# Adding the state-space blocks' entry states in one piece on VectorE at step 47, not spread over steps 39 to 46

## The chip, the cores and the metric

The program runs on the 8 cores of one Trainium2 chip. Every core does the same work on its own share of the tokens. The metric is the device time, in microseconds, of the slowest core. The profile shows one core, core 4, the slowest of the profiled execution.

## The reference

One inference step of a decoder layer with two parallel branches. The state-space branch is the part that the change touches:

```python
def s5_branch(u, h0_re, h0_im, ...):
    bu_re = jnp.einsum('blgc,gpc->blgp', ug, bbar_re)      # and bu_im
    # h[t] = abar * h[t-1] + bu[t], complex, for 64 groups x 64 states
    acum, bcum = lax.associative_scan(complex_affine_combine, (a_seq, bu), axis=1)
    h = acum * h0 + bcum
    y = einsum(h_re, c_re) - einsum(h_im, c_im) + d * u
    ...
def trunk_layer(x, ...):
    u, q, k, v, logf, gate_ssm, gate_att = project_inputs(x, ...)   # rms_norm(x) @ w_in
    y_ssm, y_att = s5_branch(u, ...), attention(q, k, v, logf)
    merged = sigmoid(gate_ssm) * (y_ssm @ w_br_ssm) + sigmoid(gate_att) * (y_att @ w_br_att)
    x = x + merged @ w_out
    return x + (silu(xn @ w_ffn_gate) * (xn @ w_ffn_up)) @ w_ffn_down
```

There are 512 prompt tokens, of which each core finishes 64 (its "own" rows), and 8 sequences with 4 new tokens, one for each core. D_MODEL is 2048.

## The kernel before

**Weights.** All weights stream from memory in units of 128 x 1024 fp32 numbers (512 KB). SyncE issues the loads into a ring of `w_raw` slots. ScalarE rounds each unit to fp32r (`hi_to`, line 393, `w_hi`), VectorE computes the rest (`lo_to`, line 401, `w_lo` = `w_raw` - `w_hi`, in place), and TensorE does three products with the two parts. A slot of `w_hi` is free again when TensorE has used the unit that stood in it: semaphore `s_used`. In the stretch of the change there are two such slots, so the split of unit n+2 waits until TensorE is through with unit n, and TensorE waits for `w_lo` of the unit that it is at (`s_lo`).

**Stages.** First come 48 steps m = 0 to 47 (`for m in range(N_WIN * UW)`), one unit each: 24 tiles i = m // 2 of the products U (i 0 to 7), K (8 to 15) and V (16 to 23), over the window of 516 tokens (line 425). Then 64 units G0 to G63 of the gates (`N_GATES * UD`), own rows only (lines 411 to 415), then the other products, up to the feed-forward layer. G0 and G1 use the same two `w_hi` slots as before; G2 and G3 use slots that lie over the buffer `h_mix`, so their rounding on ScalarE, and whatever else lands in that area, waits for `s_scan` (in `slot_free`).

**The state recurrence.** The 64 own steps of the recurrence are cut into 8 blocks of 8 (`SCAN`). GpSimd runs the recurrence inside all blocks at once (lines 726 to 734), then the 4 new tokens (`advance`, lines 709 to 713), then the state before the own rows (lines 753 to 759), and last, block after block, the state with which each block is entered, `h_in` (lines 771 and 776). Then it raises `s_hcar` to 2 (line 778). After that VectorE multiplies the entry states by the powers of a and adds them: `add_blocks_of_states(j)`, once for each place j = 0 to 7 in a block, over all 8 blocks: four products into `h_mix` (line 1716), two additions (line 1719), a subtraction and an addition (lines 1721 and 1722). When all eight are done it raises `s_scan`. GpSimd waits for `s_scan` to store the last states and to begin gathering cache pages; the products with C (`sum_y`) need it some 54 gate units later.

**Order.** Every engine has one program written out by hand; nothing reorders it. An engine that waits holds all that stands behind it. VectorE's loop over m holds, in this order: (at the last m first `window_tile`, the copy of the finished tile out of PSUM), `lo_to`, `window_tile` after every second step, and among others `add_blocks_of_states(m - MIX_STEP)` for m = 39 to 46 with the wait for `s_hcar` at m = 39, and behind that `copy_v`. TensorE's loop over m has no wait for `s_hcar` or `s_scan`.

Of the kernel before, what the change touches and what calls it, by code (L numbers as in the profile page):

```python
# [32 lines left out]
KD, KH, KF = D_MODEL // P, D_SSM // P, D_FF // P  # L33
# [23 lines left out]
def u_win(m):  # L57

    return m + Q_EACH * min(max(m - Q_FROM, 0), UD)
# [29 lines left out]
BU_STEP = 29  # L89
SCAN = 8  # L90
Z_COL = 300
MIX_STEP = 39
CQ_TILE = 20
XO_TILE = 20
Y_STEP = 54
# [46 lines left out]
def build(nc, a):  # L142
# [215 lines left out]
    s_bu = sem("bu_summed")  # L358
# [36 lines left out]
    def lo_to(eng, last):  # L395

        while lo_done.next <= last:
            n, lo_done.next = lo_done.next, lo_done.next + 1
            s = raw_slot[n]
            eng.wait_ge(s_hi, n + 1)  # L400
            eng.tensor_tensor(w_lo[s][:, :], w_raw[s][:, :], w_hi[hi_slot[n]][:, :].bitcast(F32), ALU.subtract)\  # L401
               .then_inc(s_lo, 1)
# [59 lines left out]
    def two(ap):  # L462
        return ap.rearrange("p (a n) -> p a n", a=2)

    def pair(n):
        return ps[:, 2 * n:2 * n + 2, 0:HT]
# [13 lines left out]
    def rest_of(eng, lo, hi, src, done):  # L480
# [5 lines left out]
    s_hcar = sem("states_in_blocks")  # L486
# [20 lines left out]
    s_uz, s_hin, s_scan, s_st, s_cneg = (sem(n) for n in (  # L507
        "u_spread", "bu_scaled", "own_states_ready", "states_gathered", "c_im_negated"))
# [30 lines left out]
    with nc.Block() as block:  # L539
# [981 lines left out]
        def _(eng):  # L1521
# [132 lines left out]
            def scale_bu(t):  # L1654

                eng.wait_ge(s_bu, t + 1)
                rows = slice(4 * t, 4 * t + 4)
                fr, fi = (f_fac[:, c, rows].unsqueeze(2).broadcast_to([P, 4, OWN]) for c in range(2))
                b_re, b_im = four(4), four(5)
                dve.also(eng.tensor_tensor(hs[:, 0, rows, :], b_re, fr, ALU.mult))  # L1660
                dve.also(eng.tensor_tensor(hs[:, 1, rows, :], b_re, fi, ALU.mult))
                dve.also(eng.tensor_tensor(bu_tmp[:, 0, :, :], b_im, fi, ALU.mult))
                dve(eng, eng.tensor_tensor(bu_tmp[:, 1, :, :], b_im, fr, ALU.mult))
                dve.also(eng.tensor_tensor(hs[:, 0, rows, :], hs[:, 0, rows, :], bu_tmp[:, 0, :, :], ALU.subtract))
                dve(eng, eng.tensor_tensor(hs[:, 1, rows, :], hs[:, 1, rows, :], bu_tmp[:, 1, :, :], ALU.add))
                eng.sem_inc(s_hin, 1)
# [8 lines left out]
            def window_tile(i):  # L1675

                out, last, rs = pair(i % 2), ps[:, 2 * (i % 2) + 1, :], two(rstd[:, :])
                eng.wait_ge(s_used, u_win(UW * i + 1) + 1)
                if i < KK_TILE:
                    t = i - KU_TILE  # L1680
                    if t >= 2:
                        eng.wait_ge(s_utr, t - 1)
                    dve.also(eng.tensor_tensor(u_own[:, t, :], last[:, PAST - HT:HT], rstd[:, PAST:T], ALU.mult))
                    eng.tensor_tensor(two(stage[:, t % 2, :]), out, rs, ALU.mult).then_inc(s_win, 1)
                elif i < KV_TILE:
                    eng.tensor_tensor(two(k_t[:, i - KK_TILE, :]), out, rs, ALU.mult).then_inc(s_win, 1)
                else:
                    h = i - KV_TILE
                    if h >= 2:
                        eng.wait_ge(s_vtr, h - 1)  # L1690
                        eng.wait_ge(s_vout[h % 2], 16 * (h // 2))
                    else:
                        eng.wait_ge(s_ks, HEADS)
                    dve.also(eng.tensor_tensor(v_s[:, h, :], last[:, HT - DEC_SEQ:HT], rstd[:, SEQ:T], ALU.mult))
                    eng.tensor_tensor(two(stage[:, h % 2, :]), out, rs, ALU.mult).then_inc(s_win, 1)
# [13 lines left out]
            def add_blocks_of_states(j):  # L1709


                a_j = [a_low[:, c, :, SCAN - 1 - j].unsqueeze(2).broadcast_to([P, STILES, SCAN]) for c in range(2)]
                at_j = [hs[:, c, :, 0:OWN_P].rearrange("p s (b j) -> p s b j", j=SCAN)[:, :, :, j] for c in range(2)]
                for c in range(2):
                    for f in range(2):
                        dve.also(eng.tensor_tensor(h_mix[:, f, c, :, :], h_in[:, c, :, :], a_j[f], ALU.mult))  # L1716
                dve.settle(eng)
                for c in range(2):
                    dve.also(eng.tensor_tensor(at_j[c], at_j[c], h_mix[:, 0, c, :, :], ALU.add))
                dve.settle(eng)  # L1720
                dve.also(eng.tensor_tensor(at_j[0], at_j[0], h_mix[:, 1, 1, :, :], ALU.subtract))
                dve.also(eng.tensor_tensor(at_j[1], at_j[1], h_mix[:, 1, 0, :, :], ALU.add))
                dve.settle(eng)

            for m in range(N_WIN * UW):
                i, s = divmod(m, UW)
                if m == N_WIN * UW - 1:
                    window_tile(i)
                lo_to(eng, ahead[u_win(m)])
                if m == 1:  # L1730
                    eng.wait_ge(s_root, 1)
# [15 lines left out]
                    times_b(m - TURN_STEP - 1)  # L1747
                if 0 <= m - BU_STEP < KH:
                    scale_bu(m - BU_STEP)
                if 0 <= m - MIX_STEP < SCAN:  # L1750
                    if m == MIX_STEP:
                        eng.wait_ge(s_hcar, 2)
                        eng.wait_ge(s_bu, KH)
                    add_blocks_of_states(m - MIX_STEP)
                    if m == MIX_STEP + SCAN - 1:
                        eng.sem_inc(s_scan, 1)
                t = i - 2 - KU_TILE
                if s == 0 and 0 <= t < KH:
                    eng.wait_ge(s_utr, t + 1)
# [193 lines left out]
            for n in range(N_OUT * UD):  # L1953
                t, j = divmod(n, UD)
# [17 lines left out]
            for n in range(N_FFN * 2 * UD):  # L1972
                t, j = divmod(n, 2 * UD)
# [146 lines left out]
```

## Time and profile before

| what | us |
|---|---|
| median of 3 runs | 1158.81 |
| lowest and highest of them | 1155.96, 1186.43 |
| profiled execution, its own time | 1156.67 |
| its span on core 4, from the first to the last instruction | 1154.8 |
| spans of the 8 cores | 1147.1 to 1154.8 |
| busy: PE (TensorE), DVE (VectorE), ACT (ScalarE), POOL (GpSimd) | 1032.0, 801.0, 603.0, 285.5 |

The profiled execution's own time is 1.9 us more than its span. Lines are those of the kernel before; times of the views count from the span's start. PE is the matmuls, PEld the weight loads of TensorE, and "q" behind an engine (POOLq, SPq) its sequencer, where semaphores are raised and DMAs are issued. PEclk is the granted TensorE clock as a share of 2.4 GHz.

### The profile page before, as it was taken

Reading aid. Unit: us, or ns where it says so; the run is one execution under the profiler, and the core shown is the slowest. Engines: PE = TensorE matmul, PEld = TensorE weight load, DVE = VectorE, ACT = ScalarE, POOL = GpSimd, SP = SyncE. Lnnn points to the kernel's source line nnn. Section 1 sums busy time; section 2 is a strip of 40 time slices with the busy share of each in tenths; the row PEclk is TensorE's granted clock in tenths of the full one; section 3 lists DMA queues with packets and bytes.
Section 4 is the critical chain, followed back from the end, with each engine's and each line's share of the span. In section 5 each row is a group of like instructions: output and inputs, shape, how many; then the busy total and the mean of one; then the engine's idle time right before and its main releaser. Section 6 shows DMA issues by size and latency. Waiting matters only on the chain.

```text
span 1154.8 us, 16075 instructions; the slowest of 8 cores (1147.1 to 1154.8 us)
## 1 busy us (share of the span) xinstructions
PE 1032.0 (89%) x6196; PEld 700.4 (61%) x6196; DVE 801.0 (69%) x985; ACT 603.0 (52%) x722; POOL 285.5 (25%) x617
## 2 busy tenths in 40 slices
PE   4779999999994079899978899899999999999998
PEld 3668999999994077455534455454444444444444
DVE  5685455866840099577565698787878877777776
ACT  4523333441210014576476477867667666666665
POOL 1399088802599802002213000000000000000000
PEclk9989999999998589899989999999999999999999
DMA  9436323014221036999999999999999999999996
GB/s 275 130 114 184 126 73 110 20 55 120 75 92 41 0 104 212 326 271 289 330 320 316 314 329 328 332 321 328 329 324 337 324 329 329 327 331 326 321 337 225
DMA packets 75452, 270.64 MB, mean 234 GB/s; under 512 B 10140, under 2 KB 10308, under 8 KB 74540
## 3 DMA queue, kind: packets, MB, share of 16 engines
q1 hardware_dynamic: 68976, 251.12, 67.2%
q0 software_dynamic: 5248, 18.22, 5.1%
q8 instruction: 49, 0.80, 0.3%
q10 hardware_dynamic: 1152, 0.28, 0.1%
q14 instruction: 27, 0.22, 0.1%
HBM read 268.40 MB, written 1.18 MB: 233 GB/s over the span
## 4 chain that ended last, share of the span: by engine, by line
PE 41%; DMA 31%; DVE 13%; POOL 8%; ACT 3%; issue 3%; SPq 0%; POOLq 0%; DVEq 0%; ACTq 0%
PE ps L425 15%; DMA w_raw<-w_up 15%; DMA w_raw<-w_down 8%; PE ps L415 7%; PE ps L411 6%; PE ps L412 6%; DVE w_lo L401 6%; DMA w_raw<-w_gate 3%; ACT w_hi L393 3%; DMA page<-cache_v,idx 2%; DMA w_raw<-w_glu 2%; POOL hs L730 2%; POOL h_part L726 1%; POOL h_part L727 1%; PE ps L1128 1%
## 5 line engine op out<-in xcount | busy, mean ns | idle before, releaser
L401 DVE TENSOR_TENSOR w_lo<-w_raw,w_hi 128x1024 fp32r<-128x1024 f32 x464 | 566.1, 1231 | 265.6 <-ACT w_hi L393 255.9
L393 ACT ACTIVATE w_hi<-w_raw 128x1024 fp32r<-128x1024 f32 x464 | 488.2, 1058 | 436.5 <-PE ps L425 196.8
L425 PE MATMUL ps<-xn_hi,w_hi 128*128 128x258 f32 x768 | 163.7, 295 | 1.7 <-ACT w_hi L393 1.7
L425 PE MATMUL ps<-xn_lo,w_hi 128*128 128x258 f32 x768 | 158.9, 289 | 0.0
L425 PE MATMUL ps<-xn_hi,w_lo 128*128 128x258 f32 x768 | 102.4, 286 | 48.0 <-DVE w_lo L401 48.0
L411 PE MATMUL ps<-w_hi,x_hi 128*68 128x512 f32 x352 | 140.5, 399 | 4.5 <-ACT w_hi L393 3.9
L412 PE MATMUL ps<-w_hi,x_lo 128*68 128x512 f32 x352 | 138.6, 394 | 0.0
L425 PEld LDWEIGHTS ps<-xn_hi,w_hi 128*128 128x128 f32 x768 | 124.4, 196 | 4.6 <-issue 3.3
L425 PEld LDWEIGHTS ps<-xn_hi,w_lo 128*128 128x128 f32 x768 | 98.0, 193 | 48.2 <-DVE w_lo L401 48.2
L425 PEld LDWEIGHTS ps<-xn_lo,w_hi 128*128 128x128 f32 x768 | 123.3, 196 | 0.0
L415 PE MATMUL ps<-w_lo,x_hi 128*68 128x512 f32 x352 | 115.7, 410 | 6.4 <-DVE w_lo L401 1.5
L415 PEld LDWEIGHTS ps<-w_lo,x_hi 128*68 128x68 f32 x352 | 40.0, 138 | 66.3 <-DVE w_lo L401 56.1
L411 PEld LDWEIGHTS ps<-w_hi,x_hi 128*68 128x68 f32 x352 | 48.5, 138 | 51.1 <-ACT w_hi L393 19.5
L411 PE MATMUL ps<-w_hi,h_hi 128*68 128x512 f32 x176 | 70.2, 399 | 2.3 <-ACT w_hi L393 1.9
L412 PE MATMUL ps<-w_hi,h_lo 128*68 128x512 f32 x176 | 69.2, 393 | 0.0
L412 PEld LDWEIGHTS ps<-w_hi,x_lo 128*68 128x68 f32 x352 | 48.6, 138 | 26.4
L415 PE MATMUL ps<-w_lo,h_hi 128*68 128x512 f32 x176 | 58.0, 410 | 2.9 <-DVE w_lo L401 0.2
L411 PE MATMUL ps<-w_hi,xo_hi 128*68 128x512 f32 x128 | 52.9, 413 | 4.7 <-ACT w_hi L393 2.9
L412 PE MATMUL ps<-w_hi,xo_lo 128*68 128x512 f32 x128 | 51.2, 400 | 0.0
L1716 DVE TENSOR_TENSOR h_mix<-h_in,a_low 128x256 f32<-128x256 f32 x32 | 12.2, 444 | 54.7 <-POOLq L778 54.7
L787 POOL DMA_INDIRECT page<-cache_k,idx x16 | 19.4, 1214 | 90.9 <-PE ps L1312 89.1
L415 PE MATMUL ps<-w_lo,xo_hi 128*68 128x512 f32 x128 | 40.8, 400 | 1.1 <-DVE w_lo L401 0.4
(394 smaller groups left out, 1279.2 us busy)
## 6 DMA issues: line engine op xcount, KB each, us to landing
w_raw<-w_up SPq DMA_DIRECT2D x176, 512.0 KB
w_raw<-w_down SPq DMA_DIRECT2D x88, 512.0 KB
w_raw<-w_gate SPq DMA_DIRECT2D x64, 512.0 KB
w_raw<-w_kvu SPq DMA_DIRECT2D x48, 512.0 KB, 4.4
w_raw<-w_out SPq DMA_DIRECT2D x32, 512.0 KB
w_raw<-w_q SPq DMA_DIRECT2D x16, 512.0 KB, 4.9
w_raw<-w_br_ssm SPq DMA_DIRECT2D x16, 512.0 KB
w_raw<-w_br_att SPq DMA_DIRECT2D x16, 512.0 KB
```

The source lines that it names most:

```text
L393: act.activation(w_hi[hi_slot[n]][:, :], w_raw[s][:, :], ACT.Copy).then_inc(s_hi, 1)
L401: eng.tensor_tensor(w_lo[s][:, :], w_raw[s][:, :], w_hi[hi_slot[n]][:, :].bitcast(F32), ALU.subtract)\
L411: pe.matmul(out, hi(KU * j + kt), whi[:, cols], start=j == 0 and kt == 0, stop=False)
L412: pe.matmul(out, lo(KU * j + kt), whi[:, cols], start=False, stop=False)
L415: mm = pe.matmul(out, hi(KU * j + kt), wlo[:, kt * NT:(kt + 1) * NT], start=False, stop=j == units - 1 and kt == KU - 1)
L425: mm = pe.matmul(ps[:, bank + half, 0:HT], w[:, kt * P:(kt + 1) * P], x[:, s * KW + kt, half * HT:(half + 1) * HT], start=first, stop=last)
L726: step.also(pool.tensor_tensor(h_part[:, 0, c, :, :], own[:, c, :, :, j - 1], ar, ALU.mult))
L727: step.also(pool.tensor_tensor(h_part[:, 1, c, :, :], own[:, c, :, :, j - 1], ai, ALU.mult))
L730: step.also(pool.tensor_tensor(own[:, c, :, :, j], own[:, c, :, :, j], h_part[:, 0, c, :, :], ALU.add))
L787: pool.indirect_dma_start(page[i % CACHE][:, :], None, a["cache_k" if i < N_PAGES else "cache_v"], bass.IndirectOffsetOnAxis(ap=idx[:, i % ...
L1128: mm = pe.matmul(ps[:, 5, m * 16 * BLOCKS:(m + 1) * 16 * BLOCKS], pw_nat[:, w % 2, s, g, :, :].rearrange("p c n -> p (c n)"), u_nat[:, w / ...
L1716: dve.also(eng.tensor_tensor(h_mix[:, f, c, :, :], h_in[:, c, :, :], a_j[f], ALU.mult))
```

## The change

`MIX_STEP` goes. The wait for `s_hcar`, the wait for `s_bu`, the eight calls of `add_blocks_of_states` and the raising of `s_scan` now stand at the last step, m = 47, behind `window_tile(23)` and ahead of that step's `lo_to`. No instruction is added or dropped, and all other engines' programs are the same.

```diff
@@ the loop over m on VectorE @@
                 i, s = divmod(m, UW)
                 if m == N_WIN * UW - 1:
                     window_tile(i)
+                    eng.wait_ge(s_hcar, 2)
+                    eng.wait_ge(s_bu, KH)
+                    for j in range(SCAN):
+                        add_blocks_of_states(j)
+                    eng.sem_inc(s_scan, 1)
                 lo_to(eng, ahead[u_win(m)])
...
                 if 0 <= m - BU_STEP < KH:
                     scale_bu(m - BU_STEP)
-                if 0 <= m - MIX_STEP < SCAN:
-                    if m == MIX_STEP:
-                        eng.wait_ge(s_hcar, 2)
-                        eng.wait_ge(s_bu, KH)
-                    add_blocks_of_states(m - MIX_STEP)
-                    if m == MIX_STEP + SCAN - 1:
-                        eng.sem_inc(s_scan, 1)
```

VectorE at steps 39 and 40, before. `w_lo1_187` is the rest of unit 41, `w_lo2_188` that of unit 42; the first row on `h_mix` is the one that waits for `s_hcar`:

```order
L401 TENSOR_TENSOR w_lo1_187<-w_raw1_173,w_hi1_201 128x1024
L1694 TENSOR_TENSOR v_s_79<-ps,rstd_57 128x4
L1695 TENSOR_TENSOR stage_59<-ps,rstd_57 128x516
L1716 TENSOR_TENSOR h_mix_129<-h_in_71,a_low_91 128x256 x4
L1719 TENSOR_TENSOR hs_83<-hs_83,h_mix_129 128x32x8 x2
L1721 TENSOR_TENSOR hs_83<-hs_83,h_mix_129 128x32x8
L1722 TENSOR_TENSOR hs_83<-hs_83,h_mix_129 128x32x8
L1672 COPY v_nat_101<-ps 128x4x128
L401 TENSOR_TENSOR w_lo2_188<-w_raw2_174,w_hi0_200 128x1024
```

VectorE in the changed kernel, from step 43 (rest of unit 45, then the tile of step 43) to the wait and the first of the eight additions at step 47. `w_lo8_194` is the rest of gate unit G0:

```order
L400 TENSOR_TENSOR w_lo1_187<-w_raw1_173,w_hi1_201 128x1024
L1693 TENSOR_TENSOR v_s_79<-ps,rstd_57 128x4
L1694 TENSOR_TENSOR stage_59<-ps,rstd_57 128x516
L1671 COPY v_nat_101<-ps 128x4x128
L1817 COPY c_row_74<-ps 128x5
L400 TENSOR_TENSOR w_lo2_188<-w_raw2_174,w_hi0_200 128x1024
L400 TENSOR_TENSOR w_lo3_189<-w_raw3_175,w_hi1_201 128x1024
...
L400 TENSOR_TENSOR w_lo8_194<-w_raw8_180,w_hi0_200 128x1024
L1693 TENSOR_TENSOR v_s_79<-ps,rstd_57 128x4
L1694 TENSOR_TENSOR stage_59<-ps,rstd_57 128x516
L1715 TENSOR_TENSOR h_mix_129<-h_in_71,a_low_91 128x256 x4
```

So seven rests (units 42 to 47 and G0) and the tiles of steps 41 to 47 now stand ahead of the wait for `s_hcar`, where only the rest of unit 41 and older ones did. What follows the last of the eight, before:

```order
L1722 TENSOR_TENSOR hs_83<-hs_83,h_mix_129 128x32x8
L1694 TENSOR_TENSOR v_s_79<-ps,rstd_57 128x4
L1695 TENSOR_TENSOR stage_59<-ps,rstd_57 128x516
L401 TENSOR_TENSOR w_lo9_195<-w_raw9_181,w_hi1_201 128x1024
L401 TENSOR_TENSOR w_lo0_186<-w_raw0_172,w_hi4_204 128x1024
```

and in the changed kernel:

```order
L1721 TENSOR_TENSOR hs_83<-hs_83,h_mix_129 128x32x8
L400 TENSOR_TENSOR w_lo9_195<-w_raw9_181,w_hi1_201 128x1024
L400 TENSOR_TENSOR w_lo0_186<-w_raw0_172,w_hi4_204 128x1024
```

The rest of G1 (`w_lo9_195`) is the first work behind the additions in both; the last tile's copy moved from behind them to ahead of them.

## Rows read from the trace of the kernel before

**Rows 1.** Waits of the whole run: engine, line <- releaser: us, times, longest.

```profile
DVE h_mix L1716 <- POOLq L778: 54.7, 1, 54.7
PE ps L425 <- DVE w_lo L401: 48.0, 1, 48.0
```

**Rows 2.** Windows: us, busy of PE, PEld, DVE, ACT, POOL, PEclk, DMA share, GB/s.

```profile
340.00:360.00 20.00, 20.00 (x169) 20.00 (x168) 2.65 (x4) 3.18 (x3) 18.90 (x36) 1.00 0.31 104
360.00:380.00 20.00, 0.48 (x5) 0.27 (x3) 0.00 (x0) 0.00 (x0) 17.81 (x53) 0.60 0.00 0
380.00:400.00 20.00, 0.00 (x0) 0.00 (x0) 0.00 (x0) 0.00 (x0) 17.74 (x79) 0.50 0.00 0
420.00:440.00 20.00, 19.80 (x152) 19.79 (x153) 19.55 (x39) 2.13 (x2) 0.00 (x0) 0.91 0.36 121
...
800.00:900.00 100.00, 96.61 (x391) 47.83 (x389) 79.61 (x71) 68.88 (x71) 0.00 (x0) 1.00 1.00 327
```

**Rows 3.** Timeline of PE: start, us, what, count, idle before and releaser.

```profile
360.08 0.40 PE L425 MATMUL ps<-xn_lo,w_hi 128*128 128x258 f32 x2
408.44 3.68 PE L425 MATMUL ps<-xn_hi,w_lo 128*128 128x258 f32 x16 [47.96 <-DVE w_lo L401]
420.19 1.05 PE L1244 MATMUL ps<-ones,cum_p 8*128 8x2 f32 x8 [2.27 <-DVEq L1817]
421.81 0.57 PE L425 MATMUL ps<-xn_hi,w_hi 128*128 128x258 f32 x2
427.25 2.11 PE L425 MATMUL ps<-xn_hi,w_lo 128*128 128x258 f32 x16
441.25 0.41 PE L425 MATMUL ps<-xn_hi,w_hi 128*128 128x258 f32 x2
445.12 2.10 PE L425 MATMUL ps<-xn_hi,w_lo 128*128 128x258 f32 x16
447.06 0.60 PE L1154 MATMUL ps<-ident,stage 128*128 128x128 f32 x4
449.42 0.45 PE L411 MATMUL ps<-w_hi,xo_hi 128*68 128x512 f32 x1 [1.76 <-DVE stage L1695]
450.86 0.39 PE L411 MATMUL ps<-w_hi,xo_hi 128*68 128x512 f32 x1
```

**Rows 4.** Timeline of DVE.

```profile
345.33 1.23 DVE L401 TENSOR_TENSOR w_lo<-w_raw,w_hi 128x1024 fp32r<-128x1024 f32 x1 [4.57 <-ACT w_hi L393]
401.92 2.27 DVE L1716 TENSOR_TENSOR h_mix<-h_in,a_low 128x256 f32<-128x256 f32 x4 [54.69 <-POOLq L778]
406.56 0.69 DVE L1672 COPY v_nat<-ps 128x512 f32<-128x512 f32 x1
444.48 1.42 DVE L1716 TENSOR_TENSOR h_mix<-h_in,a_low 128x256 f32<-128x256 f32 x4
447.74 0.61 DVE L1722 TENSOR_TENSOR hs<-hs,h_mix 128x256 f32<-128x256 f32 x1
449.28 3.49 DVE L401 TENSOR_TENSOR w_lo<-w_raw,w_hi 128x1024 fp32r<-128x1024 f32 x3
```

**Rows 5.** Timeline of POOL.

```profile
345.40 1.57 POOL L732 TENSOR_TENSOR hs<-hs,h_part 128x128 f32<-128x128 f32 x1
354.70 0.54 POOL L732 TENSOR_TENSOR hs<-hs,h_part 128x128 f32<-128x128 f32 x1
355.81 0.48 POOL L726 TENSOR_TENSOR h_part<-hs,a_bar 128x128 f32<-128x128 f32 x1
359.95 0.48 POOL L726 TENSOR_TENSOR h_part<-hs,a_bar 128x128 f32<-128x128 f32 x1
363.91 0.46 POOL L726 TENSOR_TENSOR h_part<-hs,a_bar 128x128 f32<-128x128 f32 x1
402.04 2.94 POOL L781 TENSOR_SCALAR c_t<-c_t 128x1024 f32<-128x1024 f32 x1 [0.20 <-POOL h_in L776]
```

More of the change, by code:

```diff
@@ L91 @@
 Z_COL = 300
-MIX_STEP = 39
 CQ_TILE = 20
```

## The prediction

> **What bounds the kernel now.** I read the list of waits first, then the windows around its longest entries, then the timelines of the engines that they name. The waits show one that is unlike all others: VectorE stands 54.7 us for a semaphore that GpSimd raises in line 778, and TensorE stands 48.0 us for VectorE's line 401 [rows 1]. The windows show it as a hole: from 360 to 400 us TensorE, VectorE, ScalarE and the DMA queues do nothing, and GpSimd alone works [rows 2]. The timelines show the chain. VectorE ends the tile of step 39 and then waits at the first addition of the entry states until 401.92 [rows 4]. The rest of unit 42 is queued behind that wait, so TensorE, which has done the first two thirds of unit 42 by 360.5, goes on at 408.44 [rows 3]. From there to 447.06 it does the remaining third of unit 42 and units 43 to 47, while VectorE does the eight additions between its splits and is busy 19.55 of 20 us [rows 2, 3]. The last addition ends at 448.35 [rows 4], and `s_scan` is raised.
>
> Behind it the kernel is a stream of weights: DMA share 1.00 at 327 GB/s in a typical 100 us [rows 2]. So the question is how much earlier that stream can start, and its start hangs on `s_scan`: the rounding of G2 and the page gathers wait for it.
>
> **The change part by part.** In the kernel before, three pieces stand nearly in a row on the path to `s_scan`: GpSimd's chain up to 401.92, then the additions with TensorE's steps beside them. In the changed one TensorE's steps lie beside GpSimd's chain instead, and the additions have nothing beside them. The additions were already the longer part of their stretch, so what is saved is not the 54.7 us wait but only what VectorE did among the additions: the splits, the tiles and the copies of steps 39 to 46.
>
> First, TensorE. Unit 42 no longer waits. From 408.44 to 447.06 are 38.6 us. Of these, 1.6 fall away because 16 passes took 3.68 us just behind the hole and take 2.10 later; 2.3 because VectorE is no longer late with `cum_p` (the wait before 420.19); and 1.6 because the first two thirds of unit 44 took 5.44 us (421.81 to 427.25) where those of unit 47 took 3.87 (441.25 to 445.12) [rows 3]. That leaves 33.1 us, and TensorE ends unit 47 at 360.4 + 33.1, about 394 us. VectorE needs little for it: a split of 1.23 us for each step of some 6 us. The last tile is copied out at about 395, G0 is done by 397, and then TensorE stands in G1, whose rest is queued behind the additions. Its steps are thus hidden behind GpSimd's chain, with 8 us to spare to 402.
>
> Second, GpSimd's chain. It ended at 401.92 with VectorE silent for the 54.7 us before, from 347.2 on. Now VectorE works beside it: seven splits (units 42 to 47 and G0). What a split costs GpSimd there: line 732 took 1.57 us when it began at 345.40 beside the split of 345.33, and 0.54 at 354.70 with no split near [rows 4, 5], so 1.0 us for each, 7.0 for seven. GpSimd's operations behind 374 are smaller; I assume that they are held as long, since they follow each other as densely (17.74 of 20 us busy) [rows 2]. One round of the recurrence takes 4.14 us while TensorE works (355.81 to 359.95) and 3.96 when it has stopped (359.95 to 363.91) [rows 5], 4%, which on the 34 us from 360 to 394 makes 1.3 us. The two small products for `cum_s` and `cum_p` of step 41 may add half a microsecond. Together 8.8 us: `s_hcar` reaches 2 at 410.7. The bounds for this term are 0, if the splits fall into GpSimd's gaps, and 7 x 1.23 + 1.3 + 0.9 = 10.8, if each holds GpSimd for its whole length. I take 8.8, since the row that shows a collision is of the same two kinds of instruction.
>
> What this rests on can also be read as a rule. The Trainium skill, page "SBUF — State Buffer", section "Who interferes with whom", says that a VectorE instruction with two inputs in SBUF and a GpSimd instruction that reads SBUF exclude each other for the whole instruction, whichever came first. The 1.57 against 0.54 us agree with it; by the rule to its full length seven splits would cost 8.6 instead of 7.0 us, and the gain below would be 1.6 smaller. It is the rule that speaks against this change: the hole in VectorE's work was good for GpSimd.
>
> Third, the additions. The last of the eight pieces runs from 444.48 to 448.35, 3.87 us; the first takes 4.6 (401.92 to 406.5), for GpSimd's line 781 of 2.94 us stands right behind line 778 and meets it [rows 4, 5]. Both stay so: 4.6 + 7 x 3.9 = 31.9 us. They begin at 410.7 and `s_scan` comes at 442.6, against 448.4 before: 5.8 us earlier.
>
> Fourth, what TensorE has in hand at that moment. Before, it began G0 1.06 us behind the last addition, at 449.42. Now G0 (1.44 us, 449.42 to 450.86) and the first two thirds of G1 (0.95, two thirds of the same) are done, and it goes on when the rest of G1 is there, 1.2 us behind the last addition. This is a lead of 1.44 + 0.95 - 0.2 = 2.2 us. Against it stands the clock: TensorE now stands from 397 to 444, as long as the 48 us before, and restarts in the gate stage. The restart at 408.44 cost 1.6 us (3.68 for 2.10) [rows 3] beneath VectorE's additions, where it mattered little; now nothing covers it. A second slow stretch like that of 421.81 would cost another 1.6. I take one: a lead of 0.6 us, between -1.0 and 2.2.
>
> All other moved instructions cost nothing: `copy_v(4)` at step 43 waits for the first raising of `s_hcar`, which may come a microsecond or three later than TensorE reaches it (about 372 us both), but nobody needs that copy for some 20 us; the last tile's copy leaves the path. SyncE's queue gets its slots free earlier and then stands full: ten units from G0 on fit into the ring and are there long before 442, and an eleventh goes into G0's slot, which is free from 397 on, so one unit more than before is in hand, while the gathers start 2 us behind `s_scan` in both. No queue has something new behind a wait, except VectorE's own, and what stands behind it there are the rests of G1 and later units, on which TensorE waits as computed.
>
> The sum: 5.8 + 0.6 = 6.4 us earlier, all of it passed on to the weight stream, whose speed is unchanged. The profiled execution had 1156.7 us, so 1150.3. The median of the three runs shown is 2.1 above the profiled execution and the lowest 0.7 below, so I set 1150 for the changed kernel.
>
> **The rivals.** (a) GpSimd isn't slowed. Then the additions begin at 401.9 and `s_scan` comes at 433.8, 14.6 us earlier, with the lead of up to 2.2: about 1141. For it speaks that a good part of the chain behind 374 are operations of a quarter microsecond with gaps between them; against it the measured 1.57 us. (b) The stream doesn't pass it on. From 449 on TensorE, splits, six gathered pages and loads all begin at once; if the gathers and the loads, not TensorE, set the pace there, or if the clock stays at half for most of the burst, the 6 us shrink to within 2: about 1155. Against it: both gathers and loads begin earlier by the same amount. (c) Slower: GpSimd's chain is delayed more than the additions save. The place is the stretch from 347 to 402, where VectorE's seven splits, four tiles and four copies now stand beside the chain. It decides from a delay of 14.6 us on, which is over 2 us for each split: more than the split's own length, so tiles and copies would have to hold GpSimd too. A delay of 15 to 20 us would give 1157 to 1162. The rows show half of that price, so it is unlikely. (d) The 54.7 us of the wait are won as they stand in the list: about 1105. Against it: GpSimd's chain and 31.9 us of additions stand in a row and reach at least 433.8, so TensorE's standing of 48 us only moves to another place, 397 to 444.
>
> **How the numbers follow.** The forecast, 4 to 9 us faster (1148 to 1153): 0.6. Rival (a), 1139 to 1146: 0.15. Rival (b), 1153 to 1157: 0.15. Rival (c), over 1157: 0.08. Rival (d): 0.02. The range reaches from (a)'s full gain to the first of (c) and the half microsecond or two by which runs differ: 1140 to 1159. It leaves out the far ends of (a), (c) and (d), somewhat over 1 in 10. A change of 2% is 23 us, about what a measurement of this kernel can tell from no change; faster by that is only (d), 0.02; slower by that would need more than GpSimd's delay, 0.02; the rest, 0.96, is within it.
>
> **What would show each step.** In the trace of the changed kernel: TensorE's line 424 without a long wait up to about 394 us; VectorE's wait at the first addition from about 395 to 411 (402 by rival a, 417 or more by c); the eight additions without a gap in 32 us; the end of the last one at about 442.6; one TensorE wait of about 47 us for the rest of G1; operations of GpSimd that are 1.0 us too long, one for each split, seven between 350 and 411; the granted clock at half for some 4 us behind 444; DMA share 1.00 from about 455 on. The prediction would be wrong if the additions, packed, take another time for each piece than 3.9 us, if GpSimd's small operations are held much longer or shorter than the large ones, or if the weight stream gives back in the gate stage what was won.

## The result, and the profile after

The changed kernel takes 1150.2 us (median of 5 runs, 1147.93 to 1184.49; the highest is one of the disturbed executions that both kernels have, and is not compared). The kernel before has 1158.81 on the same chip. The ratio is 0.9924, with a 95% interval from 0.9904 to 0.9945: 9 us faster, between 6 and 11. The profiled execution took 1149.09 us, 7.6 us less than the profiled execution of before; its span is 1147.3 us. The profile is again that of the slowest core, which is core 1 here and was core 4 before.

The waits in the stretch from 340 to 560 us, first VectorE's, then TensorE's (us in total, times, longest), answer to [rows 1]:

```profile
DVE w_lo L400 <- ACT w_hi L392: 67.2, 35, 4.6
DVE h_mix L1715 <- POOLq L777: 15.6, 1, 15.6
...
DVE v_nat L1671 <- POOLq L735: 1.5, 1, 1.5
PE ps L414 <- DVE w_lo L400: 45.7, 1, 45.7
```

VectorE's long wait shrank from 54.7 to 15.6 us, 39 us less. TensorE's shrank from 48.0 to 45.7, and 7.6 us is what the kernel won. This is the lesson of the pair of rows: an engine's wait can go nearly away without the time going with it.

The windows (us; PE, PEld, DVE, ACT, POOL, PEclk, DMA share, GB/s) answer to [rows 2]:

```profile
340.00:360.00 20.00, 20.00 (x168) 20.00 (x167) 7.05 (x12) 3.72 (x4) 19.06 (x33) 1.00 0.30 96
360.00:380.00 20.00, 20.00 (x167) 19.85 (x166) 6.75 (x11) 4.77 (x5) 18.26 (x36) 1.00 0.45 135
380.00:400.00 20.00, 16.24 (x125) 14.77 (x123) 4.51 (x7) 3.18 (x3) 18.03 (x70) 1.00 0.62 191
400.00:420.00 20.00, 0.00 (x0) 0.00 (x0) 10.12 (x21) 0.00 (x0) 12.24 (x40) 0.54 0.12 36
420.00:440.00 20.00, 0.00 (x0) 0.00 (x0) 19.45 (x43) 0.00 (x0) 0.00 (x0) 0.50 0.00 0
...
800.00:900.00 100.00, 95.50 (x388) 47.60 (x386) 78.64 (x70) 68.57 (x70) 0.00 (x0) 1.00 1.00 330
```

The hole has moved from 360 to 400 us to 397 to 441, and what runs alone in it is no longer GpSimd's chain but the end of the chain and VectorE's additions. The weight stream behind it runs as before, at 1.00 and 330 GB/s.

The timeline of VectorE from the last tile on (start, us, what, count, idle before and releaser), which answers to [rows 4]:

```profile
393.39 0.69 DVE L1694 TENSOR_TENSOR stage<-ps,rstd 128x516 f32<-128x516 f32 x1
409.64 2.27 DVE L1715 TENSOR_TENSOR h_mix<-h_in,a_low 128x256 f32<-128x256 f32 x4 [15.56 <-POOLq L777]
...
414.28 1.43 DVE L1715 TENSOR_TENSOR h_mix<-h_in,a_low 128x256 f32<-128x256 f32 x4
...
440.25 0.60 DVE L1721 TENSOR_TENSOR hs<-hs,h_mix 128x256 f32<-128x256 f32 x1
441.00 3.73 DVE L400 TENSOR_TENSOR w_lo<-w_raw,w_hi 128x1024 fp32r<-128x1024 f32 x3
```

The additions run from 409.64 to 440.85, eight in 31.2 us. And TensorE, which answers to [rows 3]:

```profile
394.13 0.45 PE L410 MATMUL ps<-w_hi,xo_hi 128*68 128x512 f32 x1 [0.42 <-DVE stage L1694]
...
442.40 1.12 PE L414 MATMUL ps<-w_lo,xo_hi 128*68 128x512 f32 x2 [45.74 <-DVE w_lo L400]
...
447.37 0.63 PE L414 MATMUL ps<-w_lo,xo_hi 128*68 128x512 f32 x2
...
454.32 1.08 PE L1272 MATMUL ps<-k_t,q_t 128*64 128x512 f32 x4
```

The gates begin at 394.13, not at 449.42, get through G0 and the first two thirds of G1, and stand. Line 1272 (1273 before) is the first product of the prompt's scores, behind gate unit G7; it is a good mark, since it comes once at a fixed place of TensorE's program. Before, it stood at 461.94, 13.6 us behind the last addition; here it is 454.32, 13.5 us behind. So 7.6 us are there by then, and 7.6 are there at the end. That the two agree to a tenth is chance. Core against same core, the scores begin 6.6 to 11.5 us earlier, 8.5 in the mean of the eight, and the spans are 1.7 to 19.5 us shorter, 9.6 in the mean. Why single cores differ so much in the second is not shown.

GpSimd's chain, with the operations that are longer than their like; answers to [rows 5]:

```profile
351.28 1.45 POOL L725 TENSOR_TENSOR h_part<-hs,a_bar 128x128 f32<-128x128 f32 x1
...
357.26 1.47 POOL L725 TENSOR_TENSOR h_part<-hs,a_bar 128x128 f32<-128x128 f32 x1
...
363.36 1.50 POOL L726 TENSOR_TENSOR h_part<-hs,a_bar 128x128 f32<-128x128 f32 x1
...
369.01 2.15 POOL L729 TENSOR_TENSOR hs<-hs,h_part 128x128 f32<-128x128 f32 x2
...
376.69 1.27 POOL L711 TENSOR_TENSOR hs<-hs,h_prod 128x32 f32<-128x32 f32 x1
377.92 0.27 POOL L712 TENSOR_TENSOR hs<-hs,h_prod 128x32 f32<-128x32 f32 x1
...
382.48 1.27 POOL L755 TENSOR_TENSOR h_run<-h_prod 128x32 f32<-128x32 f32 x1
...
388.57 1.88 POOL L752 TENSOR_TENSOR h_prod<-h_run,f_fac 128x32 f32<-128x32 f32 x4
```

There are seven, one for each split. The splits start at 351.15, 356.96, 363.20, 369.00, 376.60, 382.41 and 388.65; three of them:

```profile
351.15 1.23 DVE L400 TENSOR_TENSOR w_lo<-w_raw,w_hi 128x1024 fp32r<-128x1024 f32 x1 [3.74 <-ACT w_hi L392]
...
376.60 1.23 DVE L400 TENSOR_TENSOR w_lo<-w_raw,w_hi 128x1024 fp32r<-128x1024 f32 x1 [3.41 <-ACT w_hi L392]
...
388.65 1.25 DVE L400 TENSOR_TENSOR w_lo<-w_raw,w_hi 128x1024 fp32r<-128x1024 f32 x1 [3.75 <-ACT w_hi L392]
```

Each operation is 1.0 to 1.1 us too long, whether its like takes 0.25, 0.27 or 0.48 us, or, for several in one row, 0.88 or 1.05; together 7.1 us. One more is held by another instruction of VectorE with two inputs in SBUF, the product for `cum_p`. Line 733 takes 0.53 to 0.55 elsewhere:

```profile
360.52 1.03 DVE L1809 TENSOR_TENSOR cum_p<-sel_p,cum 8x512 f32<-8x512 f32 x1
```

```profile
360.97 1.00 POOL L733 TENSOR_TENSOR hs<-hs,h_part 128x128 f32<-128x128 f32 x1
```

### The profile page after: what moved, and what is told of

It is laid out like the page before. It is cut to its first block, busy times and chain, and to the rows that moved or that the text cites. A ratio compares the mean times of both kernels' runs of the same rounds, so it can differ in the third digit from the quotient of the medians.

```text
span 1147.3 us, 16069 instructions; the slowest of 8 cores (1132.9 to 1147.3 us)
## 1 busy us (share of the span) xinstructions
PE 1028.5 (90%) x6196; PEld 696.6 (61%) x6196; DVE 801.8 (70%) x985; ACT 604.4 (53%) x722; POOL 296.9 (26%) x617
## 4 chain that ended last, share of the span: by engine, by line
PE 37%; DMA 34%; DVE 13%; POOL 9%; ACT 4%; issue 2%; SPq 0%; POOLq 0%; DVEq 0%; ACTq 0%
PE ps L424 15%; DMA w_raw<-w_up 15%; DMA w_raw<-w_down 9%; PE ps L414 6%; DVE w_lo L400 6%; PE ps L410 5%; PE ps L411 5%; ACT w_hi L392 3%; DMA w_raw<-w_gate 3%; DMA page<-cache_v,idx 3%; DMA w_raw<-w_glu 2%; POOL hs L729 2%; POOL h_part L725 1%; POOL h_part L726 1%; PE ps L1127 1%
## 5 line engine op out<-in xcount | busy, mean ns | idle before, releaser
L414 PEld LDWEIGHTS ps<-w_lo,xo_hi 128*68 128x68 f32 x128 | 17.8, 143 | 61.7 <-DVE w_lo L400 50.5
```

The source lines that it names most:

```text
L414: mm = pe.matmul(out, hi(KU * j + kt), wlo[:, kt * NT:(kt + 1) * NT], start=False, stop=j == units - 1 and kt == KU - 1)
```

## The experiments

Three sets of runs on other chips, each beside the kernel before. Its median was 1151.5, 1150.3 and 1156.1 us there, so kernels are compared as ratios to it, and the places in the traces in us. On the chip of the first set the runs of the kernel before lie between 1149.4 and 1164.4 us, and a ratio goes by the runs taken beside the kernel in question. So it can differ by up to half a per cent from that of the medians; the intervals cover the difference.

**One piece, at step 39.** The other half of the change: packed, but not moved.

```diff
-                if 0 <= m - MIX_STEP < SCAN:
-                    if m == MIX_STEP:
-                        eng.wait_ge(s_hcar, 2)
-                        eng.wait_ge(s_bu, KH)
-                    add_blocks_of_states(m - MIX_STEP)
-                    if m == MIX_STEP + SCAN - 1:
-                        eng.sem_inc(s_scan, 1)
+                if m == MIX_STEP:
+                    eng.wait_ge(s_hcar, 2)
+                    eng.wait_ge(s_bu, KH)
+                    for j in range(SCAN):
+                        add_blocks_of_states(j)
+                    eng.sem_inc(s_scan, 1)
```

> The eight additions stand in one piece, but at step 39 where their first one was, not at step 47. It does one half of the change (packing) without the other (the place). My theory: what is won by the change is that TensorE's steps 42 to 47 lie beside GpSimd's chain; packing alone loses, since those steps then lie neither beside the chain nor beside the additions. The wait stays 54.7 us, the additions run from 402 to 434 with TensorE standing, then the 33 us of TensorE's steps follow, so the gates begin at about 470 instead of 449: 1175 to 1180 us. Rival: the gain is from packing (fewer changes between kinds of work on VectorE); then at most 1152 us.

Measured: 1172.45 us, median against median 21 us slower than the kernel before; the ratio is 1.0139 (1.0078 to 1.0199). Its waits and its first scores:

```profile
DVE h_mix L1716 <- POOLq L778: 54.8, 1, 54.8
...
PE ps L425 <- DVE w_lo L401: 74.7, 1, 74.7
```

```profile
482.79 1.08 PE L1273 MATMUL ps<-k_t,q_t 128*64 128x512 f32 x4
```

The scores come 20.9 us later than before. `s_scan` is raised at 432, 9 us earlier than in the changed kernel, and it helps nothing, since TensorE's steps 42 to 47 follow after it. Packing loses; the place wins.

**Half of the additions.**

```diff
-                    for j in range(SCAN):
+                    for j in range(SCAN // 2):
```

> The changed kernel with four of the eight additions left out (the places 4 to 7 of each block keep their states without the entry state; so its outputs are not the reference's). My theory: the additions stand bare on the path, and all that is taken from them is passed on to the end: 15.6 us of the 31.2 go, so the last addition ends at about 425 and the time is about 1134.5. Rival (b) of the prediction: the stream of weights and gathers behind them sets its own pace and gives part back; then 1140 to 1150.

The kernel leaves out the additions for the places 4 to 7 of each block. Measured: 1125.79 us, ratio 0.9736 (0.9678 to 0.9794). Against the changed kernel's run in the next set (1140.47, where the kernel before had 1150.3 and not 1151.5) these are some 15 us less, by the ratios 20, with an interval of some 7 us to either side. The first scores stand at:

```profile
440.16 1.08 PE L1272 MATMUL ps<-k_t,q_t 128*64 128x512 f32 x4
```

That is 14.2 us earlier than in the changed kernel. The additions stand bare on the path. They are 15.2 us shorter (16.0 for 31.2), and of these 14.2 are there at the scores and, as well as the times can tell, all at the end.

**A second collision, and its control.** At steps 40 to 46, behind the split, one more VectorE instruction over 128 x 1024 numbers.

```diff
                 lo_to(eng, ahead[u_win(m)])
+                if 40 <= m < 47:
+                    cells = h_mix[:, :, :, :, :].rearrange("p f c s j -> p (f c s j)").rearrange("p (a n) -> p a n", a=2)
+                    dve(eng, eng.tensor_tensor(cells, xn_hi[:, 0:2, 0:512].bitcast(F32),
+                                               xn_hi[:, 2:4, 0:512].bitcast(F32), ALU.add))
```

> The changed kernel with one more VectorE instruction at each of the steps 40 to 46: an addition of 128 x 1024 numbers with both inputs in SBUF, the form of a split, written to a buffer that nobody reads then. VectorE has room for it at these steps. My theory: each one that meets GpSimd's chain holds it 1.0 us as a split does, so the wait for the chain ends 6 to 7 us later than in the changed kernel (at about 416 instead of 409.6) and the time is 1156 to 1157. Rival: GpSimd's delay is not from VectorE's instructions with two inputs but from TensorE and the DMA being at work: then the wait ends at 410 and the time stays at 1150.

The control has this instead:

```diff
+                if 40 <= m < 47:
+                    cells = h_mix[:, 0, 0, 0, 0:2]
+                    dve(eng, eng.tensor_reduce(cells, xn_hi[:, 0:2, 0:512].bitcast(F32), AX_X, ALU.add))
```

> As the run with a second collision, but the added instruction at steps 40 to 46 is a reduction over the same 128 x 1024 numbers, with one input in SBUF and two numbers out. The Trainium skill, page SBUF - State Buffer, section Who interferes with whom, says that a VectorE instruction with at most one SBUF input, outside the two-port modes, doesn't contend with GpSimd. My theory, which takes that rule: the wait ends at 409 to 410 as in the changed kernel, and the time stays at 1150. Rival: any work of VectorE beside the chain holds GpSimd; then 416 and 1156 to 1157.

The start of the additions, first with the second collision, then in the control:

```profile
416.28 2.27 DVE L1715 TENSOR_TENSOR h_mix<-h_in,a_low 128x256 f32<-128x256 f32 x4 [21.57 <-POOLq L777]
```

```profile
409.15 2.27 DVE L1715 TENSOR_TENSOR h_mix<-h_in,a_low 128x256 f32<-128x256 f32 x4 [15.27 <-POOLq L777]
```

With it the chain ends 6.6 us later than in the changed kernel, of which 0.6 stand there already at the split ahead of the moved part (345.48 against 344.91), so 6.1 are of the added instructions; the control leaves the chain where it was. In the first, GpSimd is held twice in a row at each of the seven steps, 14 operations by 0.85 to 1.1 us each, 13.2 in all:

```profile
351.82 1.48 POOL L725 TENSOR_TENSOR h_part<-hs,a_bar 128x128 f32<-128x128 f32 x1
353.26 1.47 POOL L726 TENSOR_TENSOR h_part<-hs,a_bar 128x128 f32<-128x128 f32 x1
```

In the control the second of the two, beside a reduction from 352.05 to 353.26, is not held:

```profile
352.46 0.48 POOL L726 TENSOR_TENSOR h_part<-hs,a_bar 128x128 f32<-128x128 f32 x1
```

The times are 1148.1 us (0.9965, 0.9928 to 1.0003) and 1140.75 us (0.9871, 0.9813 to 0.9929), beside 0.9912 for the changed kernel in its own set. By medians, 1148.1 is 3.4 below the kernel before, where the changed kernel is 9.8 below: 6.4 us lost with the collision. The control is 10.7 below, which can't be told from 9.8. The two runs themselves, of one chip and one set, are 7.4 us apart. So the delay of the chain is of VectorE's instructions of this form, and it reaches the end; the times, good to some microseconds, can't tell whether in full. It is not VectorE's being busy: in the control it is as busy.

**The changed kernel again.**

> The changed kernel once more, so that the other runs of this set have it beside them on the same chip. Expected: 0.992 of the kernel before, the wait for GpSimd's chain ends at 409.5, the last addition at 441.

Measured: 1140.47 us, ratio 0.9912 (0.9888 to 0.9936); the additions began at 409.70, after a wait of 15.3 us. A second chip agrees with the first.

**The additions in the gate stage.** The wait and the additions leave step 47 and stand in the loop over the gate units. For that two more edits: the place of `h_mix`, and no wait for `s_scan` on the two late slots of `w_hi`.

```diff
-    h_mix = at("h_mix", [P, 2, 2, STILES, SCAN], F32, o_w)
...
+    h_mix = at("h_mix", [P, 2, 2, STILES, SCAN], F32, o_past_ring + 3 * SLOT)
...
-            if offset in over_mix:
-                eng.wait_ge(s_scan, 1)
...
                 lo_to(eng, ahead[U_GATE + m])
                 if m == 1:
                     copy_v(HEADS - 1)
+                j, at_once = divmod(m - 10, 2)
+                if 0 <= j < SCAN and at_once == 0:
+                    if j == 0:
+                        eng.wait_ge(s_hcar, 2)
+                        eng.wait_ge(s_bu, KH)
+                    add_blocks_of_states(j)
+                    if j == SCAN - 1:
+                        eng.sem_inc(s_scan, 1)
```

> The wait for the chain and the eight additions stand in the gate stage, one at every second of the gate units G10 to G24, so TensorE has gate units to do beside the additions. For that the products' buffer lies where the sixth gathered page comes later, and G2 and G3 don't wait for the additions. My theory (the stall of 46 us is there only because the additions stand alone): TensorE has no long wait; VectorE sets the pace from 411 to about 469; the gathers start after the last addition and the stream of loads and gathers then has a lead of some 9 us over the changed kernel: 0.984 of the kernel before, about 9 us less than the changed kernel. Rival: the additions cost VectorE their 31 us wherever they stand, and since it has to split every unit, TensorE waits for it as long in the gates: the time of the changed kernel, 0.992.

Measured: 1127.18 us, ratio 0.9799 (0.9779 to 0.9818): 13 us less than the changed kernel beside it, where I expected 9. Its waits from 340 to 520 us:

```profile
DVE h_mix L1713 <- POOLq L775: 5.4, 1, 5.4
...
PE ps L412 <- DVE w_lo L398: 15.1, 4, 8.9
```

and two of its windows:

```profile
400.00:440.00 40.00, 28.51 (x117) 16.06 (x116) 31.38 (x46) 20.26 (x22) 25.40 (x54) 0.86 0.68 214
440.00:480.00 40.00, 32.21 (x118) 17.87 (x117) 38.84 (x66) 20.14 (x22) 2.63 (x4) 0.80 0.56 168
```

TensorE's wait of 45.7 us has become four of 15.1 in all, and the transfers work in the old hole. From 440 to 480 VectorE is the bound, busy 38.84 of 40. One thing came out beyond the step: the chain ended at 423.18, 13.5 us later than in the changed kernel, since 14 more splits now run beside it. That is 0.96 us each, nearly the price of before.

The same with one addition at each of the units G10 to G17 (`divmod(m - 10, 1)`):

> As the run before, but one addition at each of the units G10 to G17. The states are ready earlier (about 457) and the gathers start earlier, but VectorE is late for TensorE at eight units in a row. My theory: the stream of transfers decides, whose lead over the changed kernel is 9 to 10 us in both, so the same within 2 us as with every second unit. Rival: the pace of TensorE decides, then this one is slower by the warm-up of the clock.

Measured: 1129.1 us, ratio 0.9824 (0.98 to 0.9847), 2 us more, with intervals that overlap. Its sum of waits isn't larger for the splits but for the prompt's probabilities (10.0 and 3.9 us), which VectorE computes late. This didn't tell the two apart.

**The gathers first.** As the run at every second unit, and in GpSimd's program:

```diff
+            pool.wait_ge(s_used, U_GATE)
+            for i in range(CACHE - 1):
+                gather(i)
             pool.wait_ge(s_scan, 1)
...
-            pool.wait_ge(s_used, U_GATE)
-            for i in range(N_PAGES + CACHE):
+            for i in range(CACHE - 1, N_PAGES + CACHE):
                 gather(i)
```

> As the run with the additions at every second unit from G10 on, and GpSimd gathers the first five pages before it waits for the additions, not after. My theory, that the transfers decide behind the stall: five pages of 512 KB at 327 GB/s, 8 us, are taken out of the later stream and lie in a stretch where the queues have time: 8 us less than without it, 0.977 of the kernel before. Rival: the pace of VectorE and TensorE decides there; then no difference.

Measured: 1122.5 us, ratio 0.9758 (0.9738 to 0.9777), 4.7 us less than without it; I expected 8. The gathers run from 428 on instead of from 479:

```profile
427.68 1.23 POOL L784 DMA_INDIRECT page<-cache_k,idx  x1 [0.30 <-issue]
```

Its windows:

```profile
400.00:440.00 40.00, 28.90 (x116) 15.88 (x113) 30.95 (x44) 20.05 (x22) 31.18 (x60) 0.81 0.86 264
...
480.00:520.00 40.00, 40.00 (x283) 23.32 (x282) 30.07 (x32) 24.39 (x25) 10.19 (x9) 0.96 0.92 282
```

The DMA share from 400 to 440 is 0.86, without the gathers there 0.68; but from 480 to 520 it is 0.92, where it was 0.99: what the transfers had in hand there was not all of use, since TensorE is busy 40 of 40 us in that stretch. So it was partly the one, partly the other.

**Two units later.** The same from G12 to G26 (`divmod(m - 12, 2)`).

> As the run with the gathers first, but the eight additions stand at every second unit from G12 to G26 instead of G10 to G24. In that run VectorE still waits 5.9 us for the chain at G10, and two units take about that long, so the wait nearly goes. My theory: 0 to 5 us less than the run with the gathers first (0.972 to 0.976 of the kernel before); most of the wait is hidden already where the transfers set the pace. Rival: the two more splits hold GpSimd's chain 2 us more, the states and the sixth page come later, and it is slower by up to 3 us.

Measured: 1131.49 us beside 1156.13, ratio 0.9771 (0.9694 to 0.9849), which can't be told from 0.9758. The wait for the chain didn't shrink as I had thought (5.4 us, it had been 5.9), since the chain too ends later, at 426.7 and not at 423.4 (in the mean of the eight cores 1.7 us later): two more splits run beside it. And TensorE's waits from 340 to 520 us only changed their kind: those for splits fell from 15.9 to 9.4 us, those for the prompt's probabilities rose from 5.6 to 11.7. The version with the gathers first is the best of those tried: 1122.5 us, 27.8 less than the kernel before and 18 less than the changed one on its chip.

**The rest of G1 first.**

```diff
                     window_tile(i)
+                    lo_to(eng, U_GATE + 1)
                     eng.wait_ge(s_hcar, 2)
```

> The changed kernel with one thing moved: the rest of gate unit G1 is computed ahead of the wait for the chain, not behind the eight additions. It tests the fourth term of the prediction (what TensorE has in hand at the end of the additions). My theory: TensorE finishes G1 before it stands, and goes on with G2 when its rest is there, some 2.4 us behind the last addition instead of 1.5 with a third of G1 and a transpose to do first: 1 to 2 us are won, of which the half clock at the restart leaves 1: 0.991 of the kernel before, not to be told from 0.992 by time, but the product behind G7 begins 1 us earlier in the trace than the 13.5 us behind the last addition of the changed kernel. Rival: the transfers set the pace there, and nothing moves.

Measured: 1145.29 us beside 1156.13, ratio 0.9885 (0.9807 to 0.9962), too wide to tell it from the changed kernel. The last addition and the first scores in its trace:

```profile
440.64 0.60 DVE L1721 TENSOR_TENSOR hs<-hs,h_mix 128x256 f32<-128x256 f32 x1
```

```profile
453.21 1.08 PE L1272 MATMUL ps<-k_t,q_t 128*64 128x512 f32 x4
```

The scores stand 12.0 us behind the last addition, against 13.5 in the changed kernel: 1.5 us are won there. On seven of the eight cores it is 11.9 to 12.2, on one 13.3; in the changed kernel 13.2 to 13.7 on all. Moving TensorE's work moves the scores, so TensorE, not the transfers, sets the pace right behind the hole.

## Why the prediction came out as it did

It said 1150.0 us and 6.4 us faster; measured were 1150.2 and 7.6 between the two profiled executions. The mechanism stood. The terms were off by 0.4 to 0.7 us each: the chain's delay and the additions each came out 0.7 below the forecast, the changed kernel's trace ran 0.4 ahead, and TensorE had 0.5 less in hand. That makes the 1.2 us between 6.4 and 7.6. That 1150.0 meets the median 1150.2 is partly luck. The sum was taken from the profiled execution; 6.4 us below the median of before would be 1152.4, and the kernel won 9 by the medians.

- **TensorE's steps beside the chain.** Forecast to end at about 394; the first gate product starts at 394.13. That unit 42 and those behind it no longer wait is seen in the windows.
- **The delay of GpSimd's chain**, forecast 8.8 us. The additions began at 409.64 and not at 401.92, 7.7 later; the traces differ by 0.4 at the split ahead of the moved part (344.91 against 345.33), so the delay is 8.1. The price of 1.0 us for each split, taken from one collision, held for all seven, the quarter-microsecond operations among them: 0.27 became 1.27. This was an assumption and is now shown, by the seven rows (7.1 us) and by the second collision (6.1 us for seven, none of which met a gap). The two small products added half a microsecond, as forecast. What was set too high is TensorE's share: of the 1.3 us put down for it, some 0.5 are left of the 8.1.
- **The additions**, forecast 31.9 us, took 31.2. The term was sized from pieces of 3.87 us beside a working TensorE; alone they take 3.80 (409.64 to 414.28 for the first, then 414.28 to 418.08). The first one's meeting with line 780 is there as forecast, 2.27 for 1.43.
- **What TensorE has in hand**, forecast 0.6 us, was 0.1 (13.6 against 13.5 us from the last addition to the scores). This is the term that was mis-sized most for its length. The granted clock was at 0.50 until 444 and 0.74 from 444 to 448, so the rest of G1 (1.12 us), the transpose behind it (1.06, it takes 0.60) and most of G2 ran slowly. From start to start these took 1.8 us longer than the same work before (0.5, 0.3 and 1.0), against 1.6 forecast, and the lead without the clock was 1.9 against 2.2, since the rest of G1 came 1.55 us behind the last addition and not 1.2. With the rest of G1 ahead of the wait 1.5 us come back. The 0.1 holds for the core shown: on three of the eight cores of the kernel before, the scores stood 15.1 to 15.2 us behind the last addition, not 13.6, and there the change gained 1.5 us more.
- **The stream passes it on.** In the mean of the eight cores 8.5 us at the first scores and 9.6 at the end. In the run with half of the additions, 14.2 us at the scores and some 15 at the end. Rival (b), that the gain shrinks to within 2 us, is out. So is (a): the additions would have begun at 401.9.
- **Rival (c)**, that the delay outweighs the gain, was the right mechanism at half its price: with twice as many collisions the gain falls from 9.8 to 3.4 us. By this pace, an estimate from these times, the gain would be gone at some eighteen collisions (7, and 9.8 / 6.4 times 7 more).
- **The rule of the Trainium skill**, page "SBUF — State Buffer", section "Who interferes with whom", that spoke against the change: the trace agrees that a split and an operation of GpSimd exclude each other. An estimate from its full length made the delay 1.6 us longer than the sum's; measured is 1.0 for each split, of 1.23 us. In the first six of the seven rows GpSimd's operation begins 0.0 to 0.3 us behind the split. The three of 0.48 us end 0.35 us behind the split's end, the two of a quarter microsecond 0.1 behind it (of these five splits two took 1.42 and 1.31 us, the others 1.23). So in these rows an operation is held until 0.1 to 0.2 us ahead of the split's end. The same section says that a VectorE instruction with at most one input in SBUF, outside the two-port modes, doesn't contend. The control agrees: its reductions of 1.21 us left the chain's end at 409. The reduction differs from the addition also in that it writes two numbers; but the tile at 358.37, which reads PSUM and one SBUF operand and writes 516, didn't hold GpSimd either:

```profile
358.37 0.68 DVE L1694 TENSOR_TENSOR stage<-ps,rstd 128x516 f32<-128x516 f32 x1
```

```profile
358.69 0.49 POOL L726 TENSOR_TENSOR h_part<-hs,a_bar 128x128 f32<-128x128 f32 x1
```

Left open is why an added instruction right behind a split cost 0.87 us in the mean and not 1.0, and how the gain of the gathers moved ahead splits between the transfers and TensorE.

## What to carry to other kernels

Where an engine waits long for a chain and then has a block of work of its own, count three things, the chain, the block and the others' work between, and ask which two lie beside each other: here the change traded one cover for another and won only the 15.2 us by which the additions became shorter without the splits and copies among them (46.4 to 31.2), less the 7.7 by which they began later. Then look at what is left bare, here the block of additions: give the other engines work beside it whose buffers don't hang on it (with one buffer moved for that, 13 us). And price what is put beside a dense GpSimd chain by its VectorE instructions with two SBUF inputs, 0.9 to 1.0 us for each one of 128 x 1024 numbers here.

## What the runs showed of the hardware

An operation of GpSimd that meets a VectorE split is longer by nearly the same time whatever its own length: 1.27 for 0.27 us, 1.47 for 0.48. The loss goes both ways, though less: in the run with the second collision the added instruction took 1.28 to 1.56 us, where a split, of the same form, takes 1.23 when it meets nothing. And the second of GpSimd's two copies of the last states, 0.29 us in the kernel before, took 1.29 in the changed one, for it now meets the first of the splits queued behind the additions:

```profile
440.98 0.28 POOL L793 COPY st_own<-hs 128x64 f32<-128x64 f32 x1 [27.41 <-DVEq L1732]
441.21 1.29 POOL L794 COPY st_own<-hs 128x64 f32<-128x64 f32 x1
```

It lies ahead of the gathers, which thus start 3.1 us behind the last addition (443.96), not 2.1 as before and as the prediction took it.
